# Latents squared out of PSUM, a shorter routing chain and overlapped work behind the last expert, in a one-core trunk kernel

## Chip, cores and metric

The kernel runs on 1 core of one Trainium2 chip. The metric is the device time in microseconds of one execution of the whole program. Engines are named as the profile does: PE is TensorE's matmuls (PEld its weight loads), DVE is VectorE, ACT is ScalarE, POOL is GpSimd, SP is SyncE, which here issues the loads. A q behind a name is the engine's sequencer.

## What is computed

A trunk of two layers on 16 meta tokens and 256 tokens of 1024 features, all in fp32:

```python
# layer 0
h = h + recurrent_mixer(rmsnorm(h, norm_mix[0]), ...)
h = h + (silu(hn @ w1) * (hn @ w3)) @ w2            # D_FF 2816, hn = rmsnorm(h, norm_ffn[0])
# layer 1: latent attention
ckv = rmsnorm(h, g_src) @ kv_w_down                 # 256 latents and 32 for rope
c_lat = rmsnorm(ckv[..., :256], g_latent);  k_pe = rope(ckv[..., 256:], cos, sin)
kv = c_lat @ w_up                                   # 16 heads, keys 64 and values 64
c_q = rmsnorm(rmsnorm(h, norm_mix[1]) @ w_dq, g_q)  # 384 latents
q = c_q @ w_uq;  h = h + attention(q, k, v) @ w_o
# layer 1: mixture, 8 experts of 3584, the top 2 of each token
logits = hf @ w_router                              # hf = rmsnorm(h, norm_ffn[1])
gates = softmax(top2(logits))
out = h + sum_e gate[:, e] * ((silu(hf @ w1[e]) * (hf @ w3[e])) @ w2[e])
return rmsnorm(out, norm_final)[:, 16:]
```

## The kernel before, in words

Activations lie by feature: 128 partitions of features, tokens along the free dimension. A product of full precision is made of three in fp32r: each operand is split into a high part (a copy to fp32r by ACT) and a low part (the difference, by DVE), and PE does high by high, high by low and low by high (`three`, L413 to L415, with weights stationary; `moving`, L809 to L811, with tokens stationary). So every weight unit goes through SP's load, ACT's `split_hi` (L383) or `moe_hi` (L682), DVE's `split_lo` (L391) or `moe_lo` (L688), and PE. The order on each engine is the order in which the code is written; semaphores join the engines. There is no scheduler.

A norm is a chain over three engines: ACT squares (`norm_square`, L512), PE sums over features with a matrix of ones (`norm_sum`, L516, plain fp32, two passes each), ACT takes the root, DVE the reciprocal (`norm_inv`, L530), and DVE scales and splits (`norm_scale`, L538 and L542) with ACT's high parts between.

**At the latents**: the key/value down projection gives two banks of latents and one of rope rows, the query down projection three banks. DVE copies the latents from PSUM to SBUF (`latent_kv` L1607, `latent_q` L1629), ACT squares the copies, and PE sums the query squares behind the first value products of head 0. DVE's mean (L1613) joins the two norms. Only then come the products of the query heads.

**At the routing**: behind the output projection PE turns the rows of h back to token order (`rows_of`), ACT copies and squares them (`rows_in`, L1326 and L1328), DVE multiplies with the gain into `hf`. DVE scales the logits (L1702), compares them (L1709 to L1715), PE ranks the chosen tokens with a triangle and ones (L2079, L2082), DVE makes `place` and `pick` (L1726 to L890), PE gathers the tokens of expert 0 by products with `pick` (`gather`, L710), ACT and DVE split them (`xe_hi` L821, `xe_lo` L883) and the expert's 42 weight units of 1 MB follow (`run_tensor`, `run_scalar`, `run_vector`). Experts 1 to 6 are one loop; their tokens are fetched by POOL from a copy of `hf` in DRAM.

**Behind the last expert**: ACT and DVE split the gated output (`y_hi` L855, `y_lo` L960), PE scatters it to the tokens (L756), DVE adds four pieces to `acc` (L897). Each engine then loads the largest number of tokens of an expert into a register (L994) and jumps over the code for experts with more than 128 tokens (`overflow`, L995). ACT squares `acc` (L1359), takes the root (L1363); DVE takes the reciprocal (L1757) and scales two tiles (L1760), which SP stores.

## Time and profile before

| what | us |
|---|---|
| runs, median of 3 | 1463.81 (1462.67 to 1464.7) |
| the profiled execution's own time | 1465.06 |
| its span | 1463.3 |
| PE busy | 1417.7 (97%) |
| DVE busy | 1170.0 (80%) |
| ACT busy | 1012.7 (69%) |
| mean granted clock of TensorE | 0.988 |

The profile is that of one execution. A row of a timeline has its start from the span's begin, how long it lasted (several merged instructions together, with their count), engine, line and operation, output and inputs; in square brackets stands how long the engine had been idle before it and who ended that. An idle time counts only where the engine is the one that others wait for.

### The profile page before, as it was taken

How to read it: one execution, taken by the hardware profiler on the slowest of the kernel's cores; microseconds unless marked ns; L12 is line 12 of the kernel's file. 1: busy time of each engine (PE TensorE's matmuls, PEld its weight loads, DVE VectorE, ACT ScalarE, POOL GpSimd, SP SyncE). 2: the span in 40 equal slices, each digit the busy share in tenths (PEclk: the TensorE clock that was granted, in tenths of full speed). 3: DMA queues.
4: the chain of work that ended last, by engine and by line, in shares of the span. 5: the costliest groups of instructions: out<-in, count | busy, mean ns of one | idle time of the engine just before them, and what ended most of it. 6: DMA issues, size and time to landing. Idle time of an engine off the chain costs nothing.

```text
span 1463.3 us, 21499 instructions
## 1 busy us (share of the span) xinstructions
PE 1417.7 (97%) x7602; PEld 1216.2 (83%) x7602; DVE 1170.0 (80%) x1383; ACT 1012.7 (69%) x1259; POOL 26.8 (2%) x29
## 2 busy tenths in 40 slices
PE   9999999988998999999999999999999999999995
PEld 8889999987997887888888888888888888888884
DVE  7866665565656899888888898888888889888895
ACT  5866664445555777777777777777777777777773
POOL 0000000000000000000000000000000000001000
PEclk9999999998998999999999999999999999999998
DMA  9426556454223999999999999999999999999990
GB/s 281 144 89 198 174 172 198 152 191 147 73 88 134 358 361 382 374 373 373 356 375 381 341 383 376 354 376 371 375 354 372 381 339 388 374 368 369 393 359 31
DMA packets 211960, 427.17 MB, mean 292 GB/s; under 512 B 8000, under 2 KB 63808, under 8 KB 211904
## 3 DMA queue, kind: packets, MB, share of 16 engines
q1 hardware_dynamic: 208848, 415.88, 79.4%
q0 software_dynamic: 2912, 10.49, 1.8%
q8 instruction: 34, 0.56, 0.2%
q14 instruction: 22, 0.18, 0.0%
q10 hardware_dynamic: 144, 0.06, 0.0%
HBM read 420.63 MB, written 5.77 MB: 291 GB/s over the span
## 4 chain that ended last, share of the span: by engine, by line
PE 89%; DVE 4%; ACT 4%; issue 2%; DMA 1%; DVEq 0%; ACTq 0%; POOL 0%; POOLq 0%
PE bank L809 21%; PE bank L811 21%; PE bank L810 21%; PE bank L413 6%; PE bank L414 6%; PE bank L415 6%; PE bank L747 2%; PE bank L475 1%; PE bank L516 1%; DMA raw<-in_rnn_w_in 1%; ACT m_hi L682 1%; DVE m_lo L688 1%; ACT w_hi L458 1%; PE bank L1948 1%; DVE rstd L530 0%
## 5 line engine op out<-in xcount | busy, mean ns | idle before, releaser
L688 DVE TENSOR_TENSOR m_lo<-m_raw,m_hi 128x1024 fp32r<-128x1024 f32 x672 | 790.5, 1221 | 106.6 <-ACT m_hi L682 106.3
L682 ACT ACTIVATE m_hi<-m_raw 128x1024 fp32r<-128x1024 f32 x672 | 674.2, 1053 | 228.9 <-PE bank L811 228.9
L809 PE MATMUL bank<-m_hi,xe_hi 128*128 128x512 f32 x896 | 358.0, 400 | 2.1 <-issue 2.1
L811 PE MATMUL bank<-m_hi,xe_lo 128*128 128x512 f32 x896 | 353.8, 395 | 0.0
L810 PE MATMUL bank<-m_lo,xe_hi 128*128 128x512 f32 x896 | 353.7, 395 | 0.0
L809 PEld LDWEIGHTS bank<-m_hi,xe_hi 128*128 128x128 f32 x896 | 169.0, 189 | 39.6 <-issue 2.2
L811 PEld LDWEIGHTS bank<-m_hi,xe_lo 128*128 128x128 f32 x896 | 168.8, 188 | 39.4
L810 PEld LDWEIGHTS bank<-m_lo,xe_hi 128*128 128x128 f32 x896 | 169.0, 189 | 37.6
L809 PE MATMUL bank<-m_hi,gt_hi 128*128 128x512 f32 x448 | 178.2, 398 | 1.0 <-DVE gt_lo L877 1.0
L811 PE MATMUL bank<-m_hi,gt_lo 128*128 128x512 f32 x448 | 177.3, 396 | 0.0
L810 PE MATMUL bank<-m_lo,gt_hi 128*128 128x512 f32 x448 | 177.0, 395 | 0.0
L413 PE MATMUL bank<-a_hi,w_hi 128*128 128x272 f32 (+1 forms) x552 | 160.5, 291 | 2.5 <-DVE w_lo L464 1.7
L414 PE MATMUL bank<-a_lo,w_hi 128*128 128x272 f32 (+1 forms) x552 | 159.2, 288 | 0.0
L415 PE MATMUL bank<-a_hi,w_lo 128*128 128x272 f32 (+1 forms) x552 | 158.6, 287 | 0.0
L383 ACT ACTIVATE w_hi<-raw 128x1024 fp32r<-128x1024 f32 (+6 forms) x101 | 92.0, 952 | 65.4 <-PE bank L415 61.8
L391 DVE TENSOR_TENSOR w_lo<-raw,w_hi 128x1024 fp32r<-128x1024 f32 (+6 forms) x101 | 107.6, 1100 | 30.8 <-ACT w_hi L383 29.2
L413 PEld LDWEIGHTS bank<-a_hi,w_hi 128*128 128x128 f32 x552 | 104.3, 189 | 4.0 <-issue 1.8
L414 PEld LDWEIGHTS bank<-a_lo,w_hi 128*128 128x128 f32 x552 | 103.9, 188 | 0.3
L415 PEld LDWEIGHTS bank<-a_hi,w_lo 128*128 128x128 f32 x552 | 103.8, 188 | 0.0
L809 PEld LDWEIGHTS bank<-m_hi,gt_hi 128*128 128x128 f32 x448 | 84.5, 189 | 20.5 <-DVE gt_lo L877 1.4
L811 PEld LDWEIGHTS bank<-m_hi,gt_lo 128*128 128x128 f32 x448 | 84.4, 188 | 19.7
L810 PEld LDWEIGHTS bank<-m_lo,gt_hi 128*128 128x128 f32 x448 | 84.5, 189 | 19.0
(273 smaller groups left out, 1387.4 us busy)
## 6 DMA issues: line engine op xcount, KB each, us to landing
m_raw<-in_moe_w SPq DMA_DIRECT2D x336, 1024.0 KB, 6.0
raw<-in_ffn_w SPq DMA_DIRECT2D x22, 1024.0 KB, 5.3
raw<-in_ffn_w SPq DMA_DIRECT2D x8, 1408.0 KB, 6.2
raw<-in_rnn_w_in SPq DMA_DIRECT2D x7, 1024.0 KB, 9.7
raw<-in_attn_w_out SPq DMA_DIRECT2D x4, 1024.0 KB, 5.2
y_rows<-y_rows POOLq DMA_DIRECT2D x7, 512.0 KB, 6.4
raw<-in_rnn_w_out SPq DMA_DIRECT2D x3, 1024.0 KB, 5.5
raw<-in_q_w_up SPq DMA_DIRECT2D x4, 576.0 KB, 5.6
```

The costliest lines, as they stand in the source:

```text
L383: last = act.activation(hi, r, ACT.Copy)
L391: last = dve.tensor_tensor(lo, r, hi.bitcast(F32), ALU.subtract)
L413: pe.matmul(o, wh, xh, start=first, stop=False)
L414: pe.matmul(o, wh, xl, start=False, stop=False)
L415: return pe.matmul(o, wl, xh, start=False, stop=last)
L458: act.activation(w_hi[:, r_slot(u), R_HALVES[n]], r_raw(u)[:, R_HALVES[n]], ACT.Copy).then_inc(S("r_hi_ready"), 1)
L682: act.activation(m_hi[:, u % SPLIT, cols], m_raw[:, u % RAW, cols], ACT.Copy).then_inc(S("m_hi_ready"), 1)
L688: dve.tensor_tensor(m_lo[:, u % SPLIT, cols], m_raw[:, u % RAW, cols], m_hi[:, u % SPLIT, cols].bitcast(F32), ALU.subtract).then_inc(S("m_ ...
L747: last = pe.transpose(GT[:, j * P:(j + 1) * P], gated[:, j * P:(j + 1) * P], ident)
L809: pe.matmul(o, xh, wh, start=first, stop=False)
L810: pe.matmul(o, xh, wl, start=False, stop=False)
L811: return pe.matmul(o, xl, wh, start=False, stop=last)
```

## The change

Latents: the copies `latent_kv` and `latent_q` go. ACT squares the latents in PSUM, PE does each sum of query squares behind a query product, DVE scales out of PSUM; banks are moved so that they live long enough. The mask rows are written earlier, the last two sums of the layer norm stand after the fourth block, and the tokens' reciprocal has a place of its own (`token_rstd`).

Routing: the logits are compared unscaled. The ranks are five fp32r products of copies of the triangle and the ones. `pick` of expert 0 carries the tokens' scale, so `hf` is scaled only behind the gather, which signals each half. The split of unit 0 moves ahead of the last output projection's end, the softmax behind the gather.

The end: the last unit finishes output half Y0 before Y1; ACT squares each added half, with its table loaded ahead; the register is loaded before the last expert on ACT and DVE; one output tile is scaled on DVE and stored by SP, the other multiplied on DVE, scaled on ACT and stored from ACT's own queue.

```diff
+        def gather_first(pe):
+
+            pe.wait_ge(S("hf_gain"), 4)
+            pe.wait_ge(S("pick_ready"), 1)
+            for i, bank in enumerate((G0, G1)):
+                for k in range(4 * i, 4 * i + 4):
+                    for t in range(NO):
+                        last = pe.matmul(bank[:, (k % 4) * P:(k % 4 + 1) * P], hf[:, t, k * P:(k + 1) * P],
+                                         pick[:, t, :], start=t == 0, stop=t == NO - 1)
+                last.then_inc(S("half_gathered"), 1)
+            pe.wait_ge(S("half_gathered"), 2)
+            pe.sem_inc(S("gathered"), 1)
...
+                if not following and u == UNITS - 1:
+
+                    pe.wait_ge(S("m_lo_ready"), m * (2 * UNITS) + (2 * u + 2))
+                    for cols, bank in zip(HALVES, (Y0, Y1)):
+                        for kk in range(2):
+                            last = moving(pe, bank, gt_hi[:, c % 2, 2 + kk, :], gt_lo[:, c % 2, 2 + kk, :],
+                                          wh[:, kk, cols], wl[:, kk, cols], False, kk == 1)
+                        if bank is Y0:
+                            last.then_inc(S("y_half"), 1)
+                    last.then_inc(S("m_used"), 1)
+                    continue
...
                     else:
                         act.wait_ge(S("gates_copied"), q + 1)
+                        act.wait_ge(S("y_half"), q + 1)
                         for n, bank in enumerate((Y0, Y1)):
+                            if n:
+                                act.wait_ge(S("m_used"), used(m, u))
                             act.activation(y_hi[:, HALVES[n]], bank, ACT.Copy,
                                            scale=g_slot[:, 0:1]).then_inc(S("y_hi_ready"), 1)
...
+        def most_tokens(eng):
 
             eng.wait_ge(S("count_ready"), 1)
-            most = eng.value_load(count_i[0:1, 0:1], min_val=0, max_val=T2)
+            return eng.value_load(count_i[0:1, 0:1], min_val=0, max_val=T2)
...
+            act.wait_ge(S("w_used"), U_KV + 1)
             for k in range(KC):
-                act.wait_ge(S("latent_kv_ready"), k + 1)
-                norm_square(act, "nk", k, latent_kv[:, k, :])
-            hi_of(act, U_H, (0,))
+                norm_square(act, "nk", k, B[k][:, 0:T])
+            hi_of(act, U_H)
...
             latent_std(0, T)
-            hi_of(act, U_H, (1,))
+            for k in range(KQ - 1):
+                act.wait_ge(S("q_down_psum"), k + 1)
+                norm_square(act, "nq", k, QUERY_BANKS[k][:, 0:T2], T2)
             norm_hi(act, "nk", KC, c_hi)
-            for k in range(KQ):
-                act.wait_ge(S("latent_q_ready"), k + 1)
-                norm_square(act, "nq", k, latent_q[:, k, :], T2)
+            act.wait_ge(S("q_down_psum"), KQ)
+            norm_square(act, "nq", KQ - 1, QUERY_BANKS[KQ - 1][:, 0:T2], T2)
             latent_std(1, T2)
             norm_hi(act, "nq", KQ, cq_hi, slice(0, T2))
...
-            for q in range(4):
+            for q in range(2):
+                rows_in(q)
+            act.activation(ones_r[:, :], ones[:, :], ACT.Copy)
+            act.activation(tri_r[:, :], const[:, C_TRI:C_TRI + P], ACT.Copy)
+            act.wait_ge(S("w_used"), U_AO + 3)
+            moe_hi(act, 0, 0)
+            for q in range(2, 4):
...
-            act.wait_ge(S("rs_rows"), 1)
+
+            act.wait_ge(S("w_used"), n_units)
+            for u in range(1, SPLIT):
+                moe_hi(act, 0, u)
+            for i, bank in enumerate((G0, G1)):
+                act.wait_ge(S("half_gathered"), i + 1)
+                act.activation(xe_hi[:, 4 * i:4 * i + 4, :], bank.rearrange("p (j n) -> p j n", j=4),
+                               ACT.Copy).then_inc(S("xe_hi_ready"), 1)
+                if i == 0:
+                    act.wait_ge(S("rs_rows"), 1)
+                    act.wait_ge(S("r_shifted"), 1)
+                    for t in range(NO):
+                        last = act.activation(r_exp[:, t, :], r_exp[:, t, :], ACT.Exp, scale=rs_rows[:, 2, t:t + 1])
+                    last.then_inc(S("r_exp_ready"), 1)
+            act.wait_ge(S("gathered"), 1)
             for t in range(NO):
-                act.wait_ge(S("hf_gain"), 4)
                 act.activation(hf[:, t, :], hf[:, t, :], ACT.Copy, scale=rs_rows[:, 2, t:t + 1])\
                     .then_inc(S("hf_ready"), 1)
...
+                norm_table(act)
+                for i in range(2 * NO):
+                    n, t = i // NO, i % NO
+                    act.wait_ge(S("acc_added"), 2 * NO * q + (i + 1))
+                    act.activation(y_out[:, t, HALVES[n]], acc[:, t, HALVES[n]], ACT.Square, accum_out=ss_parts[:, t, n:n + 1])
...
+            squares(0)
+            overflow(act, most, again)
+            act.activation(small[:, 2:3], eps, ACT.Sqrt).then_inc(S("ss_ready"), 1)
+            act.wait_ge(S("ss_summed"), 2)
+            act.activation(ss[:, 1, :], ss[:, 0, :], ACT.Sqrt, bias=eps, scale=1.0 / D).then_inc(S("std_rows"), 1)
+            act.wait_ge(S("y_out_ready"), 1)
+            act.wait_ge(S("rs_rows"), 2)
+            act.activation(y_out[:, 1, :], y_out[:, 1, :], ACT.Copy,
+                           scale=ss[:, 2, 1:2]).then_inc(S("y_out1_ready"), 1)
+            act.wait_ge(S("y_out1_ready"), 1)
+            act.dma_start(out[0, P:T2, :], y_out[:, 1, :]).then_inc(S("out_landed"), 16)
...
-            norm_inv(dve, "n2")
+            dve.reciprocal(token_rstd, std[:, :]).then_inc(S("rstd_ready"), 1)
+            dve.wait_ge(S("const_landed"), 32)
             dve.wait_ge(S("w_used"), U_KV + 1)
-            for k in range(KC):
-                dve.tensor_copy(latent_kv[:, k, :], B[k][:, 0:T]).then_inc(S("latent_kv_ready"), 1)
+            rope(dve, B[4], [k_pe[NOPE:QH, :]], link)
...
+            latent_mean("nk", KC, B[3], slice(0, T))
+            lo_of(dve, U_H, (1,))
+            norm_inv(dve, "nk")
+            norm_scale(dve, "nk", KC, B, lambda k: prm("kv_lat", k), c_hi, c_lo)
+            link(dve.memset(n_max[:, :, :], 0.0))
+            latent_mean("nq", KQ, B[5], OUT_COLS)
+            norm_inv(dve, "nq", T2)
+            norm_scale(dve, "nq", KQ, QUERY_BANKS, lambda k: prm("q_lat", k), cq_hi, cq_lo, slice(0, T2))
...
+                last = dve.tensor_tensor(k_head[NOPE:QH, b, :], k_pe[NOPE:QH, :], token_rstd[NOPE:QH, :], ALU.mult)
...
             rows_gain(1)
+            moe_lo(dve, 0, 0)
             ao_add(3)
             rows_gain(2)
-            dve.wait_ge(S("rows_squared"), 4)
-            dve.tensor_reduce(rs_rows[:, 0, :], ss_parts[:, :, :], AX.X, ALU.add).then_inc(S("ss_summed"), 1)
-            rows_gain(3)
-            dve.wait_ge(S("std_rows"), 1)
-            dve.reciprocal(rs_rows[:, 2, :], rs_rows[:, 1, :]).then_inc(S("rs_rows"), 1)
-            dve.wait_ge(S("rs_rows"), 1)
+            link(dve.memset(place[:, :, :], -1.0))
...
-                last = dve.tensor_scalar(logit[:, t, :], B[6 + t][:, 0:N_EXPERTS], rs_rows[:, 2, t:t + 1], None,
-                                         ALU.mult)
+                last = dve.tensor_copy(logit[:, t, :], B[6 + t][:, 0:N_EXPERTS])
...
-            link(dve.tensor_reduce(chosen[:, :, :], view[0], AX.X, ALU.add))
-            dve.tensor_scalar(chosen[:, :, :], chosen[:, :, :], float(TOP_K), None, ALU.is_lt)\
+            link(dve.tensor_reduce(r_exp[:, :, :], view[0], AX.X, ALU.add))
+            dve.wait_ge(S("acc_set"), 3)
+            dve.tensor_scalar(chosen_r[:, :, :], r_exp[:, :, :], float(TOP_K), None, ALU.is_lt)\
                 .then_inc(S("chosen_ready"), 1)
...
+            dve.wait_ge(S("std_rows"), 1)
+            dve.reciprocal(rs_rows[:, 2, :], rs_rows[:, 1, :]).then_inc(S("rs_rows"), 1)
+            rows_gain(3)
+            dve.wait_ge(S("rs_rows"), 1)
+            dve.wait_ge(S("chosen_ready"), 1)
+            dve.wait_ge(S("ranks_psum"), 1)
+            link(dve.scalar_tensor_tensor(place_1[:, :, :], RANKS[:, 0:NO, :], 1.0, chosen, ALU.add, ALU.mult))
+            for t in range(NO):
+                last = dve.tensor_scalar(pick[:, t, :], iota_1[:, :], place_1[:, t, 0:1], rs_rows[:, 2, t:t + 1],
+                                         ALU.is_equal, ALU.mult)
+            last.then_inc(S("pick_ready"), 1)
...
+            moe_lo(dve, 0, 1)
+
+            def xe_lo_first(i, bank):
+                dve.wait_ge(S("xe_hi_ready"), i + 1)
+                dve.tensor_tensor(xe_lo[:, 4 * i:4 * i + 4, :], bank.rearrange("p (j n) -> p j n", j=4),
+                                  xe_hi[:, 4 * i:4 * i + 4, :].bitcast(F32), ALU.subtract).then_inc(S("xe_half"), 1)
+
+            xe_lo_first(0, G0)
+            xe_lo_first(1, G1)
+            dve.sem_inc(S("xe_ready"), 1)
+            moe_lo(dve, 0, 2)
...
+            overflow(dve, most, lambda m, e, q: run_vector(dve, m, e, True, False, False, q))
+            dve.wait_ge(S("ss_ready"), 1)
+            dve.tensor_reduce(ss[:, 0, :], ss_parts[:, :, 0:2], AX.X, ALU.add).then_inc(S("ss_summed"), 1)
+            dve.wait_ge(S("gains_landed"), 32)
+            dve.tensor_tensor(y_out[:, 1, :], acc[:, 1, :], g_final[:, :], ALU.mult).then_inc(S("y_out_ready"), 1)
+            dve.wait_ge(S("std_rows"), 2)
+            dve.reciprocal(ss[:, 2, :], ss[:, 1, :]).then_inc(S("rs_rows"), 1)
+            dve.wait_ge(S("rs_rows"), 2)
+            dve.scalar_tensor_tensor(y_out[:, 0, :], acc[:, 0, :], ss[:, 2, 0:1], g_final[:, :], ALU.mult,
+                                     ALU.mult).then_inc(S("y_out_ready"), 1)
...
-                if k == KD - 2:
+                if k == 3:
                     for kk in (KD - 2, KD - 1):
...
-                if n == 2:
-                    pe.wait_ge(S("latent_kv_ready"), KC)
                 product(pe, U_Q % 2, 3072, 8, P * n, QUERY_BANKS[n], b_hi, b_lo,
                         cols=OUT_COLS).then_inc(S("q_down_psum"), 1)
+                if n:
+                    norm_sum(pe, "nq", n - 1, KQ, B[5], T2)
             pe.wait_ge(S("q_down_psum"), KQ)
             pe.sem_inc(S("w_used"), 1)
+            norm_sum(pe, "nq", KQ - 1, KQ, B[5], T2)
...
+                        for t in (0, 2, 1):
+                            t0, rows = KEY_TILES[t]
+                            if s == 0 and t == 1:
+                                pe.wait_ge(S("mean_ready"), 2)
...
+            pe.matmul(RANKS[:, 0, :], tri_r[:, :], chosen_r[:, 0, :], start=True, stop=True)
+            pe.matmul(RANKS[:, 1, :], ones_r[:, :], chosen_r[:, 0, :], start=True, stop=False)
+            pe.matmul(RANKS[:, 1, :], tri_r[:, :], chosen_r[:, 1, :], start=False, stop=True)
+            pe.matmul(RANKS[:, 2, :], ones_r[:, :], chosen_r[:, 0, :], start=True, stop=False)
+            last = pe.matmul(RANKS[:, 2, :], ones_r[:, :], chosen_r[:, 1, :], start=False, stop=True)
```

DVE at the latents, before; `w_lo` are the low parts of the first heads' weights, `c_lo` those of the key latents:

```order
L1613 SCALAR_TENSOR_TENSOR normed<-bank,normed 128x272
L1621 TENSOR_TENSOR k_head<-normed,rstd 32x272 x2
L530 RECIPROCAL rstd<-std 128x272
L538 SCALAR_TENSOR_TENSOR normed<-latent_kv,params,rstd 128x272 x2
L542 TENSOR_TENSOR c_lo<-normed,c_hi 128x272 x2
L1625 MEMSET n_max 128x8
L391 TENSOR_TENSOR w_lo<-raw,w_hi 128x12x96
L391 TENSOR_TENSOR w_lo<-raw,w_hi 128x12x16 x2
L1629 COPY latent_q<-bank 128x256 x3
L1613 SCALAR_TENSOR_TENSOR normed<-bank,normed 128x256
```

and now, with the changed kernel's line numbers:

```order
L393 TENSOR_TENSOR w_lo<-raw,w_hi 128x256 x4
L1682 SCALAR_TENSOR_TENSOR normed<-bank,normed 128x272
L393 TENSOR_TENSOR w_lo<-raw,w_hi 128x12x96
L393 TENSOR_TENSOR w_lo<-raw,w_hi 128x12x16 x2
L532 RECIPROCAL rstd<-std 128x272
L540 SCALAR_TENSOR_TENSOR normed<-bank,params,rstd 128x272 x2
L544 TENSOR_TENSOR c_lo<-normed,c_hi 128x272 x2
L1690 MEMSET n_max 128x8
L1682 SCALAR_TENSOR_TENSOR normed<-bank,normed 128x256
L532 RECIPROCAL rstd<-std 128x256
```

The rope of the keys (three rows ahead of the first one of before) now precedes the first half of `w_lo`; the second half stands ahead of the reciprocal and not behind the split; `k_head` and the copies are gone from this place.

ACT at the routing, before; `rows` of h are copied to `acc`, `m_hi` are the high parts of expert 0's first units, `xe_hi` of its tokens:

```order
L1326 ACTIVATE acc<-bank 128x2x256
L1328 ACTIVATE sq,ss_parts<-bank 128x256 x2
L1326 ACTIVATE acc<-bank 128x2x256
L1328 ACTIVATE sq,ss_parts<-bank 128x256 x2
L1338 ACTIVATE rs_rows<-rs_rows,small 128x2
L1343 ACTIVATE hf<-hf,rs_rows 128x1024 x2
L1346 ACT_TABLE_LOAD
L1346 ACTIVATE r_exp<-r_exp 128x16
L682 ACTIVATE m_hi<-m_raw 128x1024 x6
L821 ACTIVATE xe_hi<-bank 128x512 x2
```

and now, with the changed kernel's line numbers:

```order
L1378 ACTIVATE tri_r<-const 128x128
L692 ACTIVATE m_hi<-m_raw 128x1024 x2
L1364 ACTIVATE acc<-bank 128x2x256
L1366 ACTIVATE sq,ss_parts<-bank 128x256 x4
L1370 ACTIVATE acc<-bank 128x2x256
L1384 ACTIVATE rs_rows<-rs_rows,small 128x2
L692 ACTIVATE m_hi<-m_raw 128x1024 x4
L1392 ACTIVATE xe_hi<-bank 128x512
L1398 ACT_TABLE_LOAD
L1398 ACTIVATE r_exp<-r_exp,rs_rows 128x8 x2
L1392 ACTIVATE xe_hi<-bank 128x512
```

Two of the six `m_hi` stand ahead of the last two row blocks, `hf` has moved behind `xe_hi`, and Exp with its table load lies between the two halves of `xe_hi`.

ACT at the end, before, from the split of the last output on:

```order
L855 ACTIVATE y_hi<-bank,g_slot 128x512 x2
L997 REGISTER_ALU
L997 COMPARE_AND_BRANCH
L996 REGISTER_ALU
L996 COMPARE_AND_BRANCH
L995 UNCONDITIONAL_BRANCH
L1359 ACTIVATE y_out,ss<-acc 128x1024 x2
L1363 ACT_TABLE_LOAD
L1363 ACTIVATE ss<-ss,small 128x2
```

and now, from the last of four squares on:

```order
L1414 REGISTER_ALU
L1415 ACTIVATE y_out,ss_parts<-acc 128x512
L1042 REGISTER_ALU
L1042 COMPARE_AND_BRANCH
L1041 REGISTER_ALU
L1041 COMPARE_AND_BRANCH
L1040 UNCONDITIONAL_BRANCH
L1424 ACTIVATE small<-small 128x1
L1426 ACTIVATE ss<-ss,small 128x2
L1429 ACTIVATE y_out<-y_out,ss 128x1024
L1432 DMA out<-y_out 128x1024
```

The squares stand ahead of the jump now, without a table load behind it, and ACT scales and stores a tile itself.

## Rows read from the trace of the kernel before

**Rows 1.** Stretches: length, busy of PE, PEld, DVE, ACT, POOL, clock, DMA share, GB/s

```profile
313.00:340.00 27.00, 18.71 (x125) 16.92 (x123) 19.33 (x37) 10.27 (x27) 0.00 (x0) 0.87 0.56 193
340.00:350.00 10.00, 7.99 (x41) 7.59 (x42) 6.15 (x19) 6.79 (x16) 0.00 (x0) 0.66 0.00 0
...
455.00:467.00 12.00, 8.18 (x43) 7.96 (x44) 8.61 (x25) 8.51 (x11) 2.26 (x4) 0.67 0.50 184
467.00:1440.00 973.00, 968.04 (x4322) 786.50 (x4321) 866.12 (x839) 737.84 (x808) 23.52 (x18) 1.00 0.99 363
...
1460.00:1461.00 1.00, 0.00 (x0) 0.00 (x0) 0.11 (x1) 0.00 (x0) 0.00 (x0) 0.50 0.99 401
```

**Rows 2.** Timeline of PE at the latents

```profile
323.40 0.28 PE L415 MATMUL bank<-b_hi,w_lo 128*128 128x256 f32 x1
328.36 0.55 PE L809 MATMUL bank<-w_hi,c_hi 128*128 128x256 f32 x1 [4.68 <-DVE w_lo L391]
...
329.77 2.76 PE L516 MATMUL bank<-sq,ones 128*128 128x256 f32 x6
...
338.02 0.38 PE L413 MATMUL bank<-cq_hi,w_hi 128*128 128x256 f32 x1 [2.98 <-DVE cq_lo L542]
```

**Rows 3.** Timeline of DVE at the latents

```profile
322.51 1.85 DVE L530 RECIPROCAL rstd<-std 128x272 f32<-128x272 f32 x1
...
326.32 1.90 DVE L391 TENSOR_TENSOR w_lo<-raw,w_hi 128x1152 fp32r<-128x1152 f32 x3
...
332.57 0.42 DVE L1613 SCALAR_TENSOR_TENSOR normed<-bank,normed 128x256 f32<-128x256 f32 x1 [3.36 <-PE bank L516]
```

**Rows 4.** Timeline of ACT at the latents

```profile
328.58 1.08 ACT L512 ACTIVATE sq<-latent_q 128x256 f32<-128x256 f32 x3 [2.80 <-DVE latent_q L1629]
```

**Rows 5.** Timeline of DVE at the routing

```profile
453.06 0.36 DVE L1702 TENSOR_SCALAR logit<-bank,rs_rows 128x8 f32<-128x8 f32 x2
...
457.68 0.24 DVE L1726 SCALAR_TENSOR_TENSOR place<-bank,chosen 128x8 f32<-128x8 f32 x2 [2.05 <-PE bank L2082]
```

**Rows 6.** Timeline of PE at the routing

```profile
450.63 0.96 PE L2061 MATMUL bank<-router,h 128*128 128x8 f32 x8
455.26 0.60 PE L2079 MATMUL bank<-chosen,const 128*128 128x8 f32 x2 [3.67 <-DVE chosen L1715]
...
459.07 5.64 PE L710 MATMUL bank<-pick,hf 128*128 128x128 f32 x32 [1.50 <-DVE pick L890]
466.76 0.47 PE L809 MATMUL bank<-m_hi,xe_hi 128*128 128x512 f32 x1 [2.06 <-issue]
```

**Rows 7.** Timeline of ACT at the routing

```profile
453.06 2.19 ACT L1343 ACTIVATE hf<-hf,rs_rows 128x1024 f32<-128x1024 f32 x2 [0.38 <-DVE rs_rows L1698]
455.27 1.28 ACT L1346 ACT_TABLE_LOAD   x1
...
456.68 5.77 ACT L682 ACTIVATE m_hi<-m_raw 128x1024 fp32r<-128x1024 f32 x6
```

**Rows 8.** Timeline behind the last expert

```profile
1445.98 1.26 ACT L855 ACTIVATE y_hi<-bank,g_slot 128x512 fp32r<-128x512 f32 x2 [7.50 <-PE bank L811]
1446.70 1.41 DVE L960 SCALAR_TENSOR_TENSOR y_lo<-bank,g_slot,y_hi 128x512 fp32r<-128x512 f32 x2 [6.66 <-ACT y_hi L855]
...
1448.35 2.48 DVE L897 TENSOR_TENSOR acc<-bank,acc 128x512 f32<-128x512 f32 x4 [0.24 <-PE bank L757]
1453.45 0.06 DVE L1754 MEMSET ss<- 128x2 f32 x1 [2.62 <-issue]
...
1455.81 1.28 ACT L1363 ACT_TABLE_LOAD   x1
...
1457.63 2.48 DVE L1760 SCALAR_TENSOR_TENSOR y_out<-acc,ss,g_final 128x1024 f32<-128x1024 f32 x2
```

**Rows 9.** Lines L994 and L995: durations in ns, shortest, median, longest, and start

```profile
L994 DVEq TENSOR_LOAD <-count_i x1: 547/547/547, 1449.7 to 1449.7; - x1
...
L995 PEldq COMPARE_BRANCH  x1: 3321/3321/3321, 1449.0 to 1449.0; - x1
```

154 lines of the change are left out of this document (55 added, 99 removed).

## The prediction, made before the changed kernel ran

> **What bounds the kernel.** I read the table of stretches first. From 467 to 1440 us TensorE is busy 968.04 of 973 us at the full granted clock (1.00, the 2.4 GHz level) [rows 1]. The change leaves the products of the experts alone there, so I look for no gain. The same table shows two stretches that are different: from 313 to 340 us TensorE works 18.71 of 27 us, and from 455 to 467 us 8.18 of 12, at a mean granted clock of 0.87 and 0.67 of full (so part of the time at 1.2 GHz). The reader should see there that the kernel loses time in three short places where TensorE waits for a chain of small operations: at the latents, at the routing, and behind the last expert. Then I read each engine's timeline in those places. The change touches exactly these three, so the sum has three terms.
>
> **Term 1, the latents.** TensorE issues the last query product at 323.40 and then stands for 4.68 us, until VectorE has the low part of the head weights; it does the first value products and the three sums of the query squares (329.77 to 332.53, half clock), and the first query head product starts only at 338.02 [rows 2]. What it waits for is a chain: squares of the copied latents on ScalarE at 328.58 [rows 4], the sums, the mean at 332.57, root, reciprocal, scaling and splitting [rows 3]. From the end of the sums to 338.02 that is 5.49 us, and the change leaves this tail as it is. The sums are what moves. VectorE's five copies out of PSUM go; ScalarE squares from PSUM as each product ends; TensorE does the sums between the products. So the last sum ends at 323.68 (end of the last product, [rows 2]), plus two earlier query sums now in between (some 0.45 us each: two passes of 256 columns, half of what a sum of rows 2 takes at half clock), one square on ScalarE (1.08/3 = 0.36, with its hand-over 0.45 [rows 4]) and the last sum (0.45). One of the two earlier sums lies between products, one after the last: 323.7 + 0.45 + 0.45, with the last square running beside the second of these, + 0.45 = 325.05. The first query head product then starts at 325.05 + 5.49 = 330.5 instead of 338.02, 7.5 us earlier.
>
> Is anything else later than that? The key latents' side: the reciprocal of the tokens' norm starts earlier, as the sums of layer squares move from the seventh block to the fourth and the final root no longer comes at the end, but VectorE is in its order behind the split of the query weights. Then it has the rope (three operations, 1.4 by the 0.42 of the mean's row), the two halves of the head weights (1.90 for the larger, some 1.45 for the other by its columns), the second reciprocal (1.85) and two scalings and two splits, 1.9 [rows 3]. Started at 314.1, with the key sums at 318, that ends at about 324.1, still before TensorE is done at 325.05. It is the next in line, with 0.9 us to spare. Two multiplications for k_head (0.42 each by the same row) move behind the copy of the values and so ahead of the first query head's rope; VectorE waits 1.4 us there for the nine products, and 0.7 of copy and 0.8 of these fill it: I charge 0.2. The mask rows, four short ScalarE copies, go behind the first quarter of the down projection, where ScalarE waits for TensorE between two weight units; if that cover were gone they would cost 4 x 0.36 = 1.4 us, by rows 4. Term 1: **-7.3 us**, between -5 (if a hand-over is longer or the key side wins) and -9.9 (below).
>
> **Term 2, routing.** Before: VectorE scales the logits at 453.06, as it first waits for the squares, a root and a reciprocal; chosen lets TensorE go after 3.67 us of idling; ten passes of rank products take from 455.26 to the placement at 457.68; pick is done and the gather starts at 459.07 [rows 5, 6]. The gather takes 5.64, and the first expert product starts at 466.76, 2.05 later [rows 6]. After: the comparison needs no scale, so it starts when the logits are in PSUM, at 451.6: 1.4 us earlier, less 0.16 for a reduction put in the middle. Chosen at 453.95. The five rank products go in one pass each as fp32r: half of 2.42 (455.26 to 457.68), so the placement starts at 455.3 with the scale done ahead of it on ScalarE and VectorE. Placement to gather shrinks from 1.39 to 0.9, as the subtraction and a reduction move behind pick: gather from 456.2 to 461.85. The first half of the gathered tokens is copied and split while the second is gathered (half of its 5.64, or up to 3.4 if the clock returns late in it). The high part of unit 0 (two of the six copies that take 5.77, [rows 7]) and its low part go into the two engines' waits before the last output product ends, and so do not stand behind the gather. So the first expert product follows the gather at once, at 461.9 instead of 466.76. ScalarE's table load for Exp (1.28, [rows 7]) sits between the two halves, from 460.3 to 461.6, and with the two short Exp the engine is free about when the second half is gathered, 461.9. The second half is split at 463.2; unit 1 needs it at 464.6. Unit 3's high part is held until 464.75 by the two hf scalings (2.19 at 453.06 before, [rows 7]) and is wanted at 470. POOL's store of hf then starts only at some 464, and its reader is the fetch of the second expert's tokens, tens of us later. Term 2: **-4.9 us**, between -3.5 (the five products save nothing, or the second half stalls unit 1) and -6 (the clock comes back sooner in the gather).
>
> **Term 3, behind the last expert.** Before: y_hi from 1445.98, y_lo to 1448.11, four additions to 1450.83, then 2.62 us in which VectorE has nothing, then two squares of 1024 columns (about 1.1 each), a table load of 1.28, root, reciprocal, two scalings up to 1460.11 and 3.2 more to the end of the span at 1463.3 [rows 8]. After: the last unit finishes Y0 six products (1.4 us, of 968 us for 4322 products) before Y1, so the first half of y_hi and y_lo is hidden; the second y_lo ends at 1447.45 and the four additions (2.48) end at 1449.97, 0.86 sooner. ScalarE squares each half as it is added, and the table was loaded in its waits; the last square of 512 ends near 1450.8. Then comes the jump over the overflow code. Where does the 2.62 come from? VectorE's register load took 547 ns and ran beside the last addition; TensorE's jump itself is recorded with 3321 ns [rows 9]. So it is the jump, not the load, and hoisting the load saves only what is not beside the additions. And now ScalarE's jump too lies on the path, after its last square is issued: 1450.1 + 2.9 = 1453.0. Then: the small root that signals (0.2), the reduction (0.2), the root beside VectorE's first product with g_final (1.28), a reciprocal (0.2), the second product (1.28, half of the 2.48 of rows 8) up to 1456.1, with the other tile scaled on ScalarE meanwhile. Both stores start at 1456.1 together. Before, 1 MB moved at 401 GB/s once it ran [rows 1], so it needs 2.6 us; from the first result ready (1458.9) to the end were 4.4 us, from the last 3.2. I take 4.2: the end at 1460.3. Term 3: **-3.0 us**, between -1.5 (jump of 3.3 on ScalarE, a slow issue there) and -4.5 (no stall at ScalarE's jump).
>
> Rows 8 and 9 show a 2.62 us hole and a 3.32 us jump, and the sum goes by them. The Trainium skill, page "Runtime: NRT & Kernel Launch", section Instruction fetch mechanics, says that a taken branch whose target is outside the two fetched pages stalls for a fetch; by that rule the hole stays and each engine pays it at its own jump, the same sum. The table load's row has 1.28 us, and 0.13 after its end ScalarE, a small Exp later, has begun the six weight copies [rows 7]. The Trainium skill, page "ScalarE: Activation LUTs", section What ACT_TABLE_LOAD costs, puts a switch at some 2.66 us with a drain; by it term 3 would be -4.4 and Exp would hold the second half until 463.3, which unit 1 just allows. The trace shows no such drain, so I go by the row.
>
> **Sum.** -7.3 - 4.9 - 3.0 = -15.2 against the profiled execution's own 1465.06, so 1449.9. That execution lies 1.25 above the median of the runs shown, 1463.81; forecast 1448.6. A measurement of this kernel can tell about 0.2% (2.9 us) from no change.
>
> **Rivals.** (a) The clock holds at the query heads (18%). From 340 to 350 us the mean granted clock was 0.66, so some 6.8 us at 1.2 GHz, of which TensorE was busy 80% [rows 1]; before them it had waited 2.98 us for the query latents [rows 2] and again for the first rope. If it stays at 2.4 GHz, up to 5.4/2 = 2.7 us more go: 1445.9. For: 24 value and key products of 0.12 after 325.05 end at 328.0, so the first wait is now 2.5, and the one of 4.68 ahead of it goes altogether. Against: the second grows by 0.2.
> (b) Part is given back (20%): the key side or a hand-over in term 1 takes 2 us, or ScalarE's and VectorE's thicker order at the start of expert 0 does. Sum -12.5: 1451.3. For: 0.9 and 0.1 us of slack. Against: the three places are far apart, and one slip doesn't carry to the next.
> (c) Slower (4%): the six jumps back of the experts' loop. Code ahead of the loops has grown on ScalarE and shrunk on VectorE, so the loops lie elsewhere on the fetched pages. If each jump back stalls as the one at the end (2.8 us) with TensorE's two units of lead used up, 6 x 2.8 = 16.8 is lost, over the 15.2 gained: 1465.4. It decides from 2.5 us a jump on. Against: TensorE idles only 5 us in the whole stretch [rows 1], which holds all six jumps. The Trainium skill's section Instruction fetch mechanics (page "Runtime: NRT & Kernel Launch") would have it so where the start of a loop lies outside the fetched pages.
> (d) The chains don't shorten (2%): the new waits (squares for the sums, the halves) land where the old ones did: 1462.5, no change.
>
> **Chances.** The forecast as worked out has 56%, own range 1447 to 1450.5. With (a), (b): faster 94%, same 2%, slower 4%. Range 1445.0 to 1452.5: it takes in (a) and (b) and the bounds of the terms in part, and leaves out (c), (d).
>
> **What would show it.** Right: first query head product near 330.5; first expert product 12 us earlier than before, near 454.6 once term 1 is off; no table load after the last addition, a hole of nearly 3 us on ScalarE between its last square and the next instruction, stores starting together about 2.5 to 3 us closer to the last expert product. The stretch of the experts should keep its length. Wrong: waits over 1 us of TensorE in the experts; a second wait over 3 us before the query heads; ScalarE past the jump without a hole.

## The result, and the profile of the changed kernel

| | before | changed |
|---|---|---|
| time, median (lowest to highest of 4 runs each, same chip) | 1464.26 us (1462.67 to 1465.56) | 1449.37 us (1448.62 to 1450.36) |
| profiled execution's own time, span | 1465.06, 1463.3 us | 1448.92, 1447.0 us |
| mean granted clock of the span | 0.988 | 0.992 |

The ratio is 0.9899, with a 95% interval from 0.9886 to 0.9911: 14.9 us less by the medians, 16.1 by the profiled executions' own times. The forecast was 1448.6, 15.2 less than the median of before that was known then, 1463.81.

Start with the stretches of the changed kernel, in the columns of rows 1. They are shifted by what was gained ahead of them: 8 us from 305 to 342, 13 in the experts.

```profile
305.00:332.00 27.00, 23.77 (x181) 22.39 (x179) 21.37 (x35) 12.05 (x27) 0.00 (x0) 0.99 0.56 200
332.00:342.00 10.00, 7.80 (x42) 7.40 (x43) 6.42 (x22) 6.91 (x16) 0.00 (x0) 0.68 0.00 0
447.00:454.00 7.00, 5.64 (x34) 5.46 (x35) 4.35 (x12) 4.17 (x7) 0.00 (x0) 0.71 0.30 95
454.00:1427.00 973.00, 968.07 (x4322) 785.97 (x4320) 867.47 (x845) 740.32 (x811) 26.00 (x22) 1.00 0.99 364
```

In the same 27 us ahead of the query heads TensorE now works 23.77 instead of 18.71 [rows 1]. In the 10 us behind, nearly nothing has changed: 7.80 against 7.99, granted clock 0.68 against 0.66. The experts' 973 us are the same to 0.03 us of busy time.

TensorE's timeline at the latents answers to rows 2:

```profile
323.28 1.33 PE L518 MATMUL bank<-sq,ones 128*128 128x256 f32 x4
324.26 0.47 PE L848 MATMUL bank<-w_hi,c_hi 128*128 128x256 f32 x1
...
330.15 0.39 PE L415 MATMUL bank<-cq_hi,w_hi 128*128 128x256 f32 x1 [2.67 <-DVE cq_lo L544]
...
333.11 0.55 PE L415 MATMUL bank<-cq_hi,w_hi 128*128 128x256 f32 x1 [1.62 <-DVEq L1711]
```

The wait of 4.68 us is gone, the values follow the last sum at once, and the wait for the query latents is 2.67 instead of 2.98. The first query head product comes 7.87 us earlier. Not all of that is the change's: the last earlier group of sums that the change doesn't touch started at 302.61 here and at 303.19 before. In the fourteen profiles of this study that point lies between 301.91 and 303.51, with no order by what was changed: scatter between executions, whose cause I leave open. From that point to the product it was 34.83 us and is 27.54: **7.29** less.

TensorE at the routing, for rows 6:

```profile
442.59 0.96 PE L2135 MATMUL bank<-router,h 128*128 128x8 f32 x8
445.72 0.38 PE L2149 MATMUL bank<-chosen_r,tri_r 128*128 128x8 f32 x1 [2.17 <-DVE chosen_r L1779]
...
448.05 5.22 PE L732 MATMUL bank<-pick,hf 128*128 128x128 f32 x32 [1.10 <-DVE pick L1790]
453.58 0.47 PE L848 MATMUL bank<-m_hi,xe_hi 128*128 128x512 f32 x1 [0.30 <-PE bank L732]
```

From the last router products to the first expert product it was 16.13 us (450.63 to 466.76, [rows 6]) and is 10.99: **5.14** less. The wait for chosen went from 3.67 to 2.17, the one for pick from 1.50 to 1.10, and the one behind the gather from 2.06 to 0.30.

VectorE, ScalarE and the queues behind the last expert, for rows 8:

```profile
1433.68 1.28 ACT L523 ACT_TABLE_LOAD   x1
1433.70 0.75 DVE L1002 SCALAR_TENSOR_TENSOR y_lo<-bank,g_slot,y_hi 128x512 fp32r<-128x512 f32 x1 [0.57 <-ACT y_hi L897]
1434.37 2.47 DVE L939 TENSOR_TENSOR acc<-bank,acc 128x512 f32<-128x512 f32 x4
1434.98 0.20 ACT L523 ACTIVATE small<-small 128x1 f32<-128x1 f32 x1
1435.09 0.62 ACT L1415 ACTIVATE y_out<-acc 128x512 f32<-128x512 f32 x1
...
1437.45 0.18 ACT L1415 ACTIVATION_READ_ACCUMULATOR y_out<-acc 128x1 f32 x1
1439.76 0.20 ACT L1424 ACTIVATE small<-small 128x1 f32<-128x1 f32 x1 [2.12 <-issue]
...
1441.40 1.28 DVE L1833 SCALAR_TENSOR_TENSOR y_out<-acc,ss,g_final 128x1024 f32<-128x1024 f32 x1
...
1442.63 0.39 ACTq L1432 DMA_DIRECT2D out<-y_out  x1
1442.71 0.37 SPq L1119 DMA_DIRECT2D out<-y_out  x1
```

The products of the last unit begin at 1427.10 (1440.09 before), and from there to the end of the span it is 19.9 us instead of 23.2: **3.3** less. The four additions end at 1436.84, the last square is read at 1437.63, and then ScalarE does nothing for 2.12 us before the small root that lets VectorE go on. The two stores are issued 0.08 us apart, and 4.3 us behind them the span ends. The jump and the register load have rows of their own:

```profile
L1036 DVEq TENSOR_LOAD <-count_i x1: 1455/1455/1455, 1313.8 to 1313.8; - x1
```

```profile
L1040 PEldq COMPARE_BRANCH  x1: 3734/3734/3734, 1435.4 to 1435.4; - x1
...
L1040 ACTq COMPARE_BRANCH  x1: 45/45/45, 1436.9 to 1436.9; - x1
```

TensorE's jump is recorded with its whole length, ScalarE's with 45 ns, though the next instruction comes 2.86 us after its start: on ScalarE a jump has to be read from the hole behind it. VectorE's load is ahead of the last expert now, where its 1455 ns cost nothing.

Together: 7.3 + 5.1 + 3.3 + 0.6 of scatter ahead of the latents = 16.3, the difference of the spans. The three terms alone are 15.7.

### The profile page after: what moved, and what is told of

Read it like the earlier page. It is cut to its first block, busy times and chain, and to the rows that moved or that the text cites. A ratio compares the mean times of both kernels' runs of the same rounds, so it can differ in the third digit from the quotient of the medians.

```text
span 1447.0 us, 21496 instructions
## 1 busy us (share of the span) xinstructions
PE 1414.7 (98%) x7597; PEld 1212.7 (84%) x7597; DVE 1167.2 (81%) x1378; ACT 1015.0 (70%) x1269; POOL 26.5 (2%) x29
## 4 chain that ended last, share of the span: by engine, by line
PE 90%; DVE 4%; ACT 3%; issue 2%; DMA 1%; DVEq 0%; POOL 0%; ACTq 0%; POOLq 0%
PE bank L848 21%; PE bank L850 21%; PE bank L849 21%; PE bank L415 6%; PE bank L416 6%; PE bank L417 6%; PE bank L773 2%; PE bank L477 1%; PE bank L518 1%; ACT m_hi L692 1%; DVE m_lo L698 1%; DMA raw<-in_rnn_w_in 1%; ACT w_hi L460 1%; PE bank L2022 1%; PE bank L1992 0%
```

## The experiments

Theory: three independent chains are shorter, and nothing else moves; the jump over the overflow code lies on the path at the end, and the half clock behind TensorE's waits is a price of the waiting. The rivals stand with each run. Distances in the profiles tell more here than the times, for two reasons. From one kernel to the next, the stretch between the first query head product and the last transposes took from 110.6 to 112.1 us, though no product in it had been changed. And the experiments were measured in three groups, each with the kernel before beside it: 1463.73 us with the first four (the three parts and the left out code), 1463.29 with the next four (short jump, early jump, the two with unread products), 1464.29 with the last four, against 1464.26 beside the changed kernel. A difference of medians between a group and the changed kernel can be off by about 1 us for that alone.

**Three parts, one at a time.** The kernel before, with the edits of one part each. The latents' core in short:

```diff
-            for k in range(KC):
-                dve.tensor_copy(latent_kv[:, k, :], B[k][:, 0:T]).then_inc(S("latent_kv_ready"), 1)
...
-                norm_square(act, "nk", k, latent_kv[:, k, :])
+                norm_square(act, "nk", k, B[k][:, 0:T])
...
+                if n:
+                    norm_sum(pe, "nq", n - 1, KQ, B[5], T2)
```

> The kernel before with the latents' part of the change alone. Theory: the first query head product moves from 338.02 to about 330.7, the routing and the end keep their lengths, and the whole gains 7.3 us (the changed kernel's rows: 7.87 at that product, of which 0.58 was already there ahead of the latents). Rival, part is given back: the routing or the loops take some back, so under 5.5 us. Rival, the 0.58 comes from the latents' part (mask rows, order of the sums): then 7.9 or more, with the 0.58 there at the last blocks before the latents.

> The kernel before with the routing part alone. Theory: the first expert product starts 5.1 us closer to the last router products, and the whole gains 4.9 to 5.1 us, nothing at the latents. Rival, the parts need each other (ScalarE's and VectorE's order at the start of the first expert): under 4 or over 6.

> The kernel before with the part behind the last expert alone (halves of the last unit, squares per half, register load ahead of the last expert, the two stores on two queues). Theory: from the last unit's first product to the end of the span 19.9 us instead of 23.2, the whole gains 3.0 to 3.3 us. Rival, the end's gain needs the other parts: under 2.

The kernel before ran at 1463.73 us beside them. Distances come from the profiles, in us:

| | before | latents alone | routing alone | end alone | changed |
|---|---|---|---|---|---|
| time, median | 1463.73 | 1456.79 | 1459.22 | 1460.81 | 1449.37 (beside 1464.26) |
| ratio, 95% interval | | 0.9946 to 0.9974 | 0.9958 to 0.9981 | 0.9973 to 0.9992 | 0.9886 to 0.9911 |
| sums of the layer to first query head product | 34.83 | 27.54 | 34.82 | 34.44 | 27.54 |
| last transposes to first expert product | 17.85 | 17.85 | 12.87 | 17.70 | 12.71 |
| first expert product to last unit | 973.33 | 973.23 | 973.53 | 973.60 | 973.52 |
| last unit to the end of the span | 23.21 | 23.22 | 23.19 | 19.79 | 19.90 |

Each part brings its whole distance alone, and leaves the others' where they were: 7.3, 5.0, 3.4. The medians give 6.9 + 4.5 + 2.9 = 14.3 of the 14.9. The rivals in which the parts need each other, or give some back, are out to about 0.4 us a distance; the times alone would not decide it, as the interval of the latents' part reaches from 3.8 to 7.9 us. The extra 0.58 is not the latents' part either: the kernel with the end alone, whose latents are those of before, has its last earlier sums at 301.92, sooner than the changed kernel. What each edit inside a part brings was measured for two of them only, the register load and the fp32r ranks (below); which of the latents' edits brings how much of the 7.3 was not taken apart.

**The jump.** First the code that is jumped over is left out on every engine, then a jump over one instruction takes its place on ScalarE and VectorE. ScalarE's edit of the second:

```diff
             squares(0)
-            overflow(act, most, again)
+            with act.If(most > P):
+                act.activation(small[:, 2:3], eps, ACT.Copy)
```

> The changed kernel without the code for experts with more than 128 tokens, on all engines; the count is still loaded into the registers. Left out: the second pass of the experts, which these inputs don't need. Theory, ScalarE's jump over that code is on the path (2.86 us from the jump's row at 1436.9 to the next instruction at 1439.76): the small root starts right behind the last read of the accumulator (1437.63), so it ends some 2.1 us sooner than the changed kernel, 1447.3. Rival, the wait is the register or the accumulator's read and not the jump: the hole stays and the time is that of the changed kernel, 1449.4.

> The changed kernel without the code for experts with more than 128 tokens, but with a jump in its place on ScalarE and VectorE, over one small instruction. Left out: the second pass of the experts, which these inputs don't need. Theory, what the jump costs is the fetch of instructions far behind it, so a jump over one instruction is nearly free: ScalarE's hole stays under 0.5 us and the time is that of the kernel without the code, 1446.7. Rival, any taken jump at this place costs 2 to 3 us: the hole is again 2 us and the time 1449.4.

1446.73 us (0.9882, 0.9866 to 0.9899) and 1446.89 us (0.9883, 0.9866 to 0.9899). ScalarE's timeline without the code, then with the short jump:

```profile
1437.94 0.19 ACT L1415 ACTIVATION_READ_ACCUMULATOR y_out<-acc 128x1 f32 x1
1438.03 0.19 ACT L1423 ACTIVATE small<-small 128x1 f32<-128x1 f32 x1
```

```profile
1438.28 0.19 ACT L1415 ACTIVATION_READ_ACCUMULATOR y_out<-acc 128x1 f32 x1
1438.37 0.19 ACT L1425 ACTIVATE small<-small 128x1 f32<-128x1 f32 x1
```

There is no hole in either. From the last unit to the end it is 17.7 us in both, 2.2 less than in the changed kernel. So neither the register, nor the read of the accumulator, nor a taken jump as such costs the 2 us: what is jumped over does. The DMA packets show why. The profile counts packets of instructions by themselves, and between the start of ScalarE's jump and the next instruction, 1436.9 to 1439.7, the changed kernel has nothing else on its DMA queues:

```profile
q14 instruction: 3, 0.02, 2.5%
```

In the two kernels without the code there is no packet of instructions from 1430 us to the end. By the Trainium skill, page "Runtime: NRT & Kernel Launch", section Instruction fetch mechanics, a taken branch stalls for a fetch where its target is outside the two fetched pages; the trace agrees, with packets of instructions behind the long jump and none behind the short one.

**The load at the end.** ScalarE's edit; VectorE's load moves the same way.

```diff
-            most = most_tokens(act)
...
             squares(0)
+            most = most_tokens(act)
             overflow(act, most, again)
```

> The changed kernel with the register loads of ScalarE and VectorE back behind the last square and the last addition. Theory, the load (483 ns on ScalarE, with two short register operations of 0.2) is issued when the last square is, and ends about 0.3 us behind it, so the hole grows by at most 0.7 us: 1449.4 to 1450.1. Rival, the load waits for something as it does on VectorE inside the experts (1455 ns): 1 to 1.5 us more, 1450.4 to 1450.9.

1450.47 us (0.9907, 0.9891 to 0.9924). ScalarE's hole:

```profile
1441.30 0.20 ACT L1423 ACTIVATE small<-small 128x1 f32<-128x1 f32 x1 [2.61 <-issue]
```

It grew from 2.12 to 2.61, and the distance from the last unit to the end from 19.90 to 20.47. The load is worth 0.6 us at its place, as the first theory had it. The median fell into the rival's range, 1.1 above the changed kernel's; the profile shows why that is no case for it: 1.4 us came at the query heads, where this execution was at half clock for longer (below).

**Moving the jump: a step that failed, and one that worked in part.** ScalarE and VectorE decide ahead of the last expert; the overflow case gets its own copy of it.

```diff
-            run_scalar(act, N_EXPERTS - 1, False, False, True)
-            squares(0)
-            overflow(act, most, again)
...
+            with act.If(most > P):
+                last_expert()
+                passes(act, again)
+                tail()
+            with act.If(most < P + 1):
+                last_expert()
+                tail()
```

> The changed kernel complete, but ScalarE and VectorE decide ahead of the last expert: the overflow case has its own copy of the last expert and of the end, and the usual case is reached by the jump there, where both engines are ahead of TensorE. Theory: the hole of 2 us behind the last square goes, as in the kernel without the code, so 1446.9, and TensorE's products of the last expert keep their times, as ScalarE and VectorE have the lead of two weight units (5.4 us) there. Rival, the jump now stalls TensorE in the last expert: it shows as a wait of 1 to 3 us there and the time is 1448 to 1450.

1451.82 us (0.9917, 0.9901 to 0.9934), 2.4 more than the changed kernel (3.4 by the kernels before beside them). Three timelines, of ScalarE, VectorE and TensorE, at the beginning of the last expert:

```profile
1319.42 1.28 ACT L692 ACT_TABLE_LOAD   x1 [4.41 <-issue]
...
1322.38 4.63 DVE L698 TENSOR_TENSOR m_lo<-m_raw,m_hi 128x1024 fp32r<-128x1024 f32 x4 [5.91 <-ACT m_hi L692]
...
1323.65 0.80 PE L848 MATMUL bank<-m_hi,xe_hi 128*128 128x512 f32 x1 [2.72 <-DVE m_lo L698]
```

The end was shorter, as hoped (18.1 us). But ScalarE stood for 4.41 us at this jump and then loaded a table at the start of the block: 5.7 us, over the 5.4 of lead. From the start of its jump (1313.1) to the next branch behind it (1319.3) it was 6.2 us; in the changed kernel, from the jump to the next instruction, 2.86. TensorE waited 2.72 us and then ran at half clock for a while (granted clock 0.50 from 1323.65 to 1326 us), and the experts took 977.5 us instead of 973.5. The rival was right, and I had priced it too low: the clock was not in it. In this profile another 1.2 us stand at the query heads, where nothing had been edited (last section).

The jump is longer here by the code of an expert, but that need not be what made it cost more. The stretch of ScalarE's jump in this kernel and in the next one, in the columns of rows 1:

```profile
1313.10:1319.30 6.20, 6.20 (x31) 5.11 (x30) 2.36 (x2) 1.91 (x3) 0.56 (x1) 1.00 1.02 353
```

```profile
1423.40:1425.90 2.50, 2.50 (x12) 1.88 (x10) 2.13 (x3) 2.11 (x3) 0.00 (x0) 1.00 0.01 3
```

Here the DMA engines are full with the experts' weights (share 1.02), and the first packet of instructions starts 4.65 us behind the jump, at 1317.75; there they are idle (0.01), and it starts 0.9 us behind, at 1424.31. From the packet to the next branch it is 1.6 us in both. So the extra time is a wait ahead of the fetch. That the weights' traffic makes it is likely; no run here has the same jump with and without the traffic.

Then the decision moved to the longest waits of the two engines, just ahead of y_hi and y_lo, with only the remainder copied.

```diff
+            def final(rest):
+                with act.If(most > P):
+                    rest()
+                    squares(0)
+                    passes(act, again)
+                    tail()
+                with act.If(most < P + 1):
+                    rest()
+                    squares(0)
+                    tail()
+
+            run_scalar(act, N_EXPERTS - 1, False, False, True, final=final)
```

> The changed kernel complete, with the decision of ScalarE and VectorE moved into the last expert, between their last weight work and y_hi and y_lo; the usual case is reached by the jump, and the overflow case has its own copy of the little that follows. ScalarE waits 6.17 us for TensorE there and VectorE 5.33 (rows of the changed kernel). Theory: the jumps (4.41 us with the loads of the register and the branch in the kernel with the early jump, and 1.28 for a table) fit into those waits, so no product of the last expert is later and the hole behind the last square is gone: from the last unit's first product to the end 17.7 us instead of 19.9, 1447.0 in all. Rival, the jumps and table load overrun by up to 1 us and y_hi is later by that: 1448.

1447.36 us (0.9884, 0.9867 to 0.9900), 2.0 under the changed kernel either way. No product of the last expert is late (973.24 us), the hole behind the last square is gone, but the distance to the end is 18.68, not 17.7. ScalarE's timeline:

```profile
1431.66 1.28 ACT L898 ACT_TABLE_LOAD   x1 [6.16 <-PE bank L850]
1432.96 1.27 ACT L898 ACTIVATE y_hi<-bank,g_slot 128x512 fp32r<-128x512 f32 x2
```

The jump fitted into the wait (1423.4 to the next branch at 1425.9, with no weights left to load), but the table load stands behind the wait, right ahead of y_hi: its first half comes 1.3 us later than in the changed kernel, and the additions end 1.0 later (1437.80 against 1436.84). A small copy ahead of the wait might pull the load forward; I have not tried that.

**TensorE kept busy.** Products that nobody reads fill its waits, at the query heads (11, and 6 ahead of the second head) and at the routing (9, and 4 ahead of the gather).

```diff
+                        for i in range(11):
+                            pe.matmul(B[1][:, 0:512], kh[:, 0, 0:P], kh[:, 0, 0:512], start=True, stop=True)
                         pe.wait_ge(S("nq_lo"), KQ)
...
+            pe.wait_ge(S("m_lo_ready"), 2)
+            for i in range(9):
+                pe.matmul(B[4][:, 0:512], m_hi[:, 0, 0:P], m_hi[:, 0, 0:512], start=True, stop=True)
             pe.wait_ge(S("chosen_ready"), 1)
```

> The changed kernel with products that nobody reads in TensorE's two waits at the query heads: 11 of 512 columns in the wait of 2.67 us before the first query head product, 6 in the wait of 1.62 before the second. Theory, the half clock from 333.1 to 338.2 comes from the idle time: the clock now holds at 2.4 GHz there, the products of that stretch (4.92 us busy) take half, and the whole gains 1 to 2.4 us, 1447 to 1448.4. Rival, chains of VectorE and ScalarE set the pace there: the clock holds but the time stays within 0.5 us of 1449.4. Rival, the clock falls for another reason: 0.41 us a product again.

> The changed kernel with products that nobody reads in the waits at the routing: 9 of 512 columns in the wait of 2.17 us before the ranks, 4 in the wait of 1.10 before the gather. Theory: the clock holds, so the five rank products go from 0.35 to under 0.25 each, the gather from 5.2 us to some 3.8 (its busy time by the granted clock of 0.73 in its stretch), and the whole gains 1.4 to 2.4 us, 1447 to 1448. Rival: the gather ends sooner but ScalarE's table load and Exp or VectorE's splits then hold the first expert products: under 0.7 us.

1447.61 us (0.9891, 0.9875 to 0.9908) and 1446.29 us (0.9888, 0.9872 to 0.9905). The second lies 0.7 below the range that I had given it; the rows below hold 1.9 us of its gain, and of the rest 0.7 us was there ahead of the latents already (last earlier sums at 301.93). Stretches of the changed kernel and of the first of the two, in the columns of rows 1:

```profile
333.15:338.45 5.30, 5.13 (x22) 4.87 (x23) 2.88 (x11) 3.01 (x7) 0.00 (x0) 0.51 0.00 0
```

```profile
333.31:338.61 5.30, 4.46 (x35) 4.29 (x36) 3.81 (x13) 3.96 (x10) 0.00 (x0) 1.00 0.00 0
```

The clock held at the 2.4 GHz level, and 35 instructions of TensorE instead of 22 fitted into the same time. The distance from the first query head product to the last transposes went from 110.72 to 109.16: 1.6 us, not the 2.5 that half of the busy time would make, since VectorE's rope then holds TensorE back: its wait ahead of the next head's keys is 0.84 us instead of 0.17. TensorE's timeline at the routing, with the second:

```profile
445.32 0.27 PE L2152 MATMUL bank<-chosen_r,tri_r 128*128 128x8 f32 x1
...
447.14 3.81 PE L732 MATMUL bank<-pick,hf 128*128 128x128 f32 x32
```

The five rank products took 0.25 to 0.27 us each instead of 0.35, the gather 3.81 instead of 5.22, and the distance from the last transposes to the first expert product was 10.80 instead of 12.71: 1.9 us.

**Everything together:**

> The changed kernel with all three: the jump in the waits of the last expert, and the unread products in TensorE's waits at the query heads and at the routing. Theory, the three places are far apart and add up: by the rows of the single ones 1.6 (query heads), 1.9 (routing) and 2.2 (end) less than the changed kernel, 1443.7. Rival, one of them needs the idle time of another: over 1445.5.

**1443.52 us** (1443.07 to 1443.78), a ratio of 0.9857 (0.9841 to 0.9874) to the kernel before: 5.9 us under the changed kernel's median. The distances are those of the single ones (109.14, 10.79, 18.66): they add up. It beats both kernels.

**The ranks in plain fp32.**

```diff
-        chosen_r = routing.sb("chosen_r", [P, NO, N_EXPERTS], F32R)
+        chosen_r = routing.sb("chosen_r", [P, NO, N_EXPERTS])
```

(and the same for the two constant factors)

> The changed kernel with the rank products in plain fp32, ten passes instead of five. Theory of the prediction: the five passes save half of 2.42 us, so from the first rank product to the gather 3.5 us instead of 2.33, and the whole 1.2 more, 1450.6. Rival: TensorE's fixed part of a product sets the time and a second pass costs little, under 0.5 us.

1451.18 us (0.9906, 0.9890 to 0.9923). TensorE's timeline:

```profile
447.16 0.57 PE L2150 MATMUL bank<-chosen_r,ones_r 128*128 128x8 f32 x2
...
450.12 6.13 PE L732 MATMUL bank<-pick,hf 128*128 128x128 f32 x30 [1.10 <-DVE pick L1790]
```

From the first rank product to the gather: 3.41 us instead of 2.33, 1.1 more, as the theory had it. But up to the first expert product it is 2.2 more: the gather takes longer too. From 446 to 455 us this kernel's granted clock was 0.50, 8.3 us past its first rank product; the changed one was back at 1.00 from 451, 5.3 past. So a microsecond of chain ahead of the gather was worth up to two in these two profiles. How much of that is the longer chain's doing is less sure: the kernel without the overflow code has the ranks and waits of the changed one, and yet its clock fell later, the ranks ran at 0.25 us each, and then the gather took 6.69:

```profile
446.96 6.69 PE L732 MATMUL bank<-pick,hf 128*128 128x128 f32 x32 [1.10 <-DVE pick L1789]
```

Its distance from the last transposes to the first expert product was 13.67; in the seven others with the same products and waits it lay between 12.71 and 12.98, and with the plain fp32 ranks it was 14.91.

## Why the prediction held, and where it was off

**Term 1** was 7.3 and is 7.3. Moved by the 0.58 of scatter, the last sum ends at 325.2 (forecast 325.05), the tail behind it is 5.54 (5.49), and the first query head product comes at 330.7 (330.5). The key side was done in time, as TensorE goes from the last sum to the values without a wait, and the two multiplications for k_head cost 0.07 instead of 0.2 (the second wait is 1.62 against 1.55).

**Term 2** was 4.9 and is 5.1. Put on the old time by the 8.04 us of the last transposes (440.87 and 448.91), each step is within 0.6: chosen at 453.7 (453.95), placement at 455.1 (455.3), gather at 456.1 to 461.3 (456.2 to 461.85), first expert product at 461.6 (461.9). I had given the gather its old 5.64; it took 5.22. The prediction treated the ranks and the gather as a sum of two lengths. The last experiment and the kernel without the overflow code show that they are tied by the clock.

**Term 3** was 3.0 and is 3.3. By the last unit's start (12.99 us): the second y_lo ends at 1447.4 (1447.45), the additions at 1449.8 (1449.97), ScalarE is past its jump at 1452.75 (1453.0), y_out is done at 1455.7 (1456.1), the end is at 1460.0 (1460.3). The step that mattered, that the hole is the jump and goes over to ScalarE, is shown by two kernels; what a load not hidden costs is 0.6. The sign asked for a hole of nearly 3 us: it is 2.86 from the start of the jump, but 2.12 behind the last read, since the jump starts before the square has ended. The table load came before the last addition, as forecast, and just in time: the first square starts 0.72 us behind the start of the additions, and it is 0.73 in the kernel with the moved decision, where the square waits for the sum alone. Its row has 1.28 us, and the next instruction comes 0.02 behind it; the Trainium skill, page "ScalarE: Activation LUTs", section What ACT_TABLE_LOAD costs, counts some 1.4 us of drain on top, which would have held the first square back and is not there; ahead of the load's row there is none either, it starts 0.01 us behind y_hi.

**The rivals.** (a) The clock did not hold by itself; made to hold, it gives 1.6 us, and my 2.7 was too high, as it took all of TensorE's busy time there as its own to shorten. (b) Nothing was given back. (c) The loop's jumps cost nothing visible: 973.33 and 973.52 us, and from 830 to 1330 us neither profile has a packet of instructions. That a jump can stall TensorE there is real, though, as the decision ahead of the last expert showed, with the table load behind it, by 4.0 us. (d) is out. The range from 1445.0 to 1452.5 was wide for what happened; the measured median is 0.8 above the forecast. That it is so near is partly luck: the three terms came out 0.5 larger together than forecast, and the medians of the kernel before alone lie between 1463.3 and 1464.3.

## What to carry to other kernels

Find the short stretches in which the busiest engine waits, follow each as a chain of rows to what ends its wait last, and price the change by the distance from one unchanged instruction to the next: three such terms came within 0.3 us each, and told more than the medians. A long conditional block at the end of a program cost its jump on the engine that had work behind it, so put the decision into an engine's longest wait, where the DMA queues are not full, and mind the table load that follows a branch. Ask of each wait of TensorE what its clock does behind it: unread products in the waits gave 1.6 and 1.9 us here.

## What the runs showed of the hardware that was not expected

- A taken jump over one instruction left no hole on ScalarE (next instruction right behind the last read) and no packet of instructions; the one over the overflow code left 2.12 us behind a read, and the one over that code and an expert's 4.41 us.
- Under full DMA traffic (share 1.02) the first packet of instructions came 4.65 us behind ScalarE's jump, with idle queues (0.01) 0.9 us behind it.
- After its waits at the query heads TensorE ran at half clock from 333 to 338 us in the changed kernel's profile (granted clock 0.76 from 330 to 333, then 0.50), but from the first query head product on in the profiles with the short jump, with the early jump and with the load at the end (0.50 already from 330 to 333 us). In these three the stretch to the last transposes took 111.9, 111.9 and 112.1 us instead of 110.7: the same waits, another moment of the fall. At the routing it fell later in one profile, and the gather then took 6.69 us instead of 5.22. What decides the moment is open.
- A table load appears at the start of a branch's block on ScalarE, 1.28 us, even where the same function (Copy) ran just ahead of the branch without one, and where a wait stands there it is taken behind the wait.
- A TENSOR_LOAD of one register took 483 ns on ScalarE and 1455 ns on VectorE inside the experts, against 547 ns at the end [rows 9].
